# Up, down and gate projections as nine phases of Strassen block products

## What was changed

The up projection becomes four phases of 1024 x 1024 (a quarter of the hidden features each), the down projection four more, in turn with them, and the gate projection a ninth. Each phase is one level of the Strassen-Winograd scheme on 2 x 2 blocks (512 x 512 of the weights, 512 x 528 of the activations): seven block products, called steps, in place of eight. A step has four pairs of output tiles; a pair is one output tile of 128 features in two banks of 264 tokens, with 4 k-tiles and three matmuls each. GpSimd forms the sums of weight blocks (S1 to S4) and most sums of activation blocks; ScalarE rounds every operand, VectorE takes the rests and combines the products. x is normalised ahead of the product (`xn`), and the square of the relu is taken in place. The embedding product moves ahead of the first phase; its result goes to device memory and is read back for the gate. All loops of these stages are unrolled.

```diff
+PHASES, STEPS, PAIRS = 9, 7, 4
+P1, P2, P6, P7, P4, P5, P3 = range(STEPS)
+LEAD, W_RING, T_RING = 3, 4, 3
+BLOCK_OF = {P1: "11", P2: "12", P6: "11", P7: "11", P4: "22", P5: "21", P3: "12"}
...
@@ GpSimd: sums of blocks, in this order in each phase
+            def make_s2(ph):
+                for j in range(PAIRS):
+                    pool.wait_ge(wr_lo_ready, nth(ph, P1, j) + 1)
+                    pool.wait_ge(s1_ready, PAIRS * ph + j + 1)
+                    pool.tensor_tensor(cols_of("11", j), cols_of("21", j), cols_of("11", j), ALU.subtract)\
+                        .then_inc(s2_ready, 1)
...
+                make_s2(ph)
+                if ph not in (0, GATE):
+                    g = first + P6
+                    for c in range(2):
...
+                            pool.tensor_tensor(piece(t_raw, g, c), quarter(xn, 0, 1, c), quarter(xn, 0, 0, c), ALU.subtract)\
+                                .then_inc(t_part, 1)
...
+                            pool.tensor_tensor(piece(t_raw, g, c), quarter(xn, 1, 1, c), piece(t_raw, g, c), ALU.subtract)\
+                                .then_inc(t_raw_ready, 1)
+                make_s4(ph)
...
+                for c in range(2):
+                    buf = a if is_down(ph) else xn
+                    pool.tensor_tensor(piece(t_raw, g, c), quarter(buf, 1, 1, c), quarter(buf, 0, 1, c), ALU.subtract)\
+                        .then_inc(t_raw_ready, 1)
+                make_s3(ph)
+                if not is_down(ph):
+                    g = first + P4
...
@@ VectorE: the rests, and the results of an up phase
+            def lo_of_w(q):
+                dve.wait_ge(wr_hi_ready, q + 1)
+                dve.tensor_tensor(wr_lo[q % W_RING][:, :, :], w_source(q), wr_hi[q % W_RING][:, :, :], ALU.subtract)\
+                    .then_inc(wr_lo_ready, 1)
...
+                dve.tensor_tensor(piece(t_lo, g, c), t_source(g, c), piece(t_hi, g, c), ALU.subtract)\
+                    .then_inc(t_lo_ready, 1)
...
+                if s == P7:
+                    dve.tensor_tensor(in_a(HK + j, 1), bank, in_a(j, 1), ALU.add).then_inc(free, 1)
+                if s == P4:
+                    dve.tensor_tensor(in_a(HK + j, 0), bank, in_a(j, 1), ALU.add).then_inc(free, 1)
+                    rectify(ph, s, j, in_a(HK + j, 0))
...
@@ TensorE: the embedding product, then all steps
+            for f in range(NCH * KT):
+                n, c = divmod(f, NCH)
+                if f < 2 * NCH:
+                    pe.wait_ge(p_free, 2 * NCH if f else NCH + 1)
+                else:
+                    pe.wait_ge(emb_free, f - 2 * NCH + 1)
...
+                product(banks[:, f % 6, 0:CH], pw_in, pp_in, terms).then_inc(emb_full, 1)
...
+            for q in range(nth(PHASES, 0, 0)):
+                g, j = divmod(q, PAIRS)
+                ph, s = divmod(g, STEPS)
...
+                    pe.wait_ge(bank_free[j], frees_before(g, j))
...
+                pe.wait_ge(wr_lo_ready, q + 1)
+                fresh = s in (P1, P6, P7, P5) or alone(ph, s, j)
+                for c in range(2):
+                    if j == 0:
+                        pe.wait_ge(t_lo_ready, 2 * g + c + 1)
+                    for k in range(HK):
+                        for p, (w, x) in enumerate(((wr_hi, t_hi), (wr_hi, t_lo), (wr_lo, t_hi))):
+                            ins_ = pe.matmul(banks[:, 2 * j + c, 0:QC], w[q % W_RING][:, k, :],
+                                             x[g % T_RING][:, k, c * QC:(c + 1) * QC],
+                                             start=(fresh and k == 0 and p == 0), stop=(k == HK - 1 and p == 2),
+                                             skip_group_check=True)
+                ins_.then_inc(prod_full, 1)
```

More of the change, by code:

```diff
@@ L47 @@
 FF = 4 * D
-BLK = 4
-NBLK = FF // P // BLK
+HT = NT // 2
+QC = NT // 4
+HK = KT // 2
+HW = HK * P
 EPS = 1e-6
@@ L176, in plan_aux, with nth, is_down, alone @@
     return plan, uses
+PHASES, STEPS, PAIRS = 9, 7, 4
+P1, P2, P6, P7, P4, P5, P3 = range(STEPS)
+LAST_DOWN, GATE = PHASES - 2, PHASES - 1
+LEAD, W_RING, T_RING = 3, 4, 3
+BLOCK_OF = {P1: "11", P2: "12", P6: "11", P7: "11", P4: "22", P5: "21", P3: "12"}
+def nth(ph, s, j):
+    return (STEPS * ph + s) * PAIRS + j
+def is_down(ph):
+    return ph % 2 == 1
+def alone(ph, s, j):
+    return (ph, s, j) in ((LAST_DOWN, P3, 0), (GATE, P2, 0))
+def frees_before(g, j):
+    extra = (g >= STEPS * LAST_DOWN + P3) + (g >= STEPS * GATE + P2) if j == 0 else 0
+    return g + extra
+def frees_after(ph, s, j):
+    return frees_before(STEPS * ph + s, j) + 1
+def plan_raw():
+    raw = {}
+    for ph in range(PHASES):
+        for s in (P6, P7) if is_down(ph) else (P6, P7, P4, P5):
+            if s == P6 and ph in (0, GATE):
+                continue
+            for c in range(2):
+                raw[STEPS * ph + s, c] = len(raw) + 1
+    return raw
+RAW_AT = plan_raw()
 def hybrid_step(nc, ins, outs):
@@ L301, in hybrid_step @@
     state_nat = place("state_nat", [2 * DEC_B, CW], F32, o_at)
-    cursor[0] = region
-    xg_hi = place("xg_hi", [P, KT, NT], F32R)
-    xg_lo = place("xg_lo", [P, KT, NT], F32R)
+    raw_at = region
+    raw = {}
+    cursor[0] = raw_at
+    for b in ("11", "12", "21", "22"):
+        raw[b] = place(f"raw{b}", [P, HK, HW], F32)
+    a_at = cursor[0]
+    a = place("a", [P, KT, NT], F32)
+    p_nat = place("p_nat", [P, NX, PLE], F32, a_at)
+    pw_hi = place("pw_hi", [P, 2, D], F32R, a_at + 4 * NX * PLE)
+    pw_at = a_at + 4 * NX * PLE + 8 * D
+    pw_raw = place("pw_raw", [P, 2, D], F32, pw_at)
+    pw_lo = place("pw_lo", [P, 2, D], F32R, pw_at)
+    sq_sum2, sq_new2, root2, rstd2 = (a[:, n, HT:NT] for n in range(4))
+    cursor[0] = region + 8 * KT * NT
+    assert a_at + 4 * KT * NT <= cursor[0]
     xt = place("xt", [P, KT, NT], F32)
@@ L326, in hybrid_step @@
[L326 to L329, removed]
-    assert cursor[0] <= region
[L331 to L336, removed]
+    y_blk = [place(f"y_blk{n}", [P, HT + SQ // 2], F32, raw_at + (0 if n < 3 else 3 * 4 * HK * HW) + n % 3 * 4 * (HT + SQ // 2))
+             for n in range(6)]
@@ new lines, in hybrid_step @@
+    w_st_at = act_at - 4 * (NT + CH) - 3 * 8 * D
+    cursor[0] = w_st_at
+    w_ring_at = [cursor[0]] + [p_at + 8 * HK * P * n for n in range(W_RING - 1)]
+    cursor[0] += 8 * HK * P
+    wr_hi = [place(f"wr_hi{n}", [P, HK, P], F32R, at_) for n, at_ in enumerate(w_ring_at[1:] + w_ring_at[:1])]
+    wr_lo = [place(f"wr_lo{n}", [P, HK, P], F32R, at_ + 4 * HK * P) for n, at_ in enumerate(w_ring_at[1:] + w_ring_at[:1])]
+    u2 = place("u2", [P, PAIRS, HT], F32)
+    xn = place("xn", [P, KT, NT], F32)
@@ new lines, in hybrid_step @@
+    assert cursor[0] >= act_at
+    t_at = cursor[0]
+    t_hi, t_lo, t_raw = [], [], []
+    for n in range(T_RING):
+        t_hi.append(place(f"t_hi{n}", [P, HK, HT], F32R))
+        t_raw.append(place(f"t_raw{n}", [P, HK, HT], F32, cursor[0]))
+        t_lo.append(place(f"t_lo{n}", [P, HK, HT], F32R))
+    assert cursor[0] <= region
+    slot_bytes = 8 * HK * HT
+    emb_st = place("emb_st", [P, 2, NT], F32, t_at + slot_bytes)
+    rstd = place("rstd", [P, NT], F32, t_at + slot_bytes + 8 * NT)
@@ L350, in hybrid_step @@
         wlo_ready = sem("wlo_ready")
-        pw_landed = [sem(f"pw_landed{s}") for s in range(2)]
+        pw_landed = sem("pw_landed")
         pw_hi_ready = sem("pw_hi_ready")
@@ L438, in hybrid_step @@
         late_free = sem("late_free")
[L439 to L443, removed]
         p_turned = sem("p_turned")
         p_hi_ready = sem("p_hi_ready")
+        p_free = sem("p_free")
+        root_done = sem("root_done")
         emb_full = sem("emb_full")
-        gate_ready = sem("gate_ready")
+        emb_free = sem("emb_free")
+        emb_stored = [sem(f"emb_stored{s}") for s in range(2)]
+        emb_landed = {b: sem(f"emb_landed{b}") for b in ("11", "12", "21", "22")}
+        raw_landed = {b: sem(f"raw_landed{b}") for b in ("11", "12", "21", "22")}
+        s1_ready = sem("s1_ready")
+        s2_ready = sem("s2_ready")
+        s3_ready = sem("s3_ready")
+        s4_ready = sem("s4_ready")
+        wr_hi_ready = sem("wr_hi_ready")
+        wr_lo_ready = sem("wr_lo_ready")
+        x_ready = sem("x_ready")
+        t_part = sem("t_part")
+        t_raw_ready = sem("t_raw_ready")
+        t_own_part = sem("t_own_part")
+        t_own_ready = sem("t_own_ready")
+        t_hi_ready = sem("t_hi_ready")
+        t_lo_ready = sem("t_lo_ready")
+        prod_full = sem("prod_full")
+        bank_free = [sem(f"bank_free{j}") for j in range(PAIRS)]
+        a_first_ready = sem("a_first_ready")
+        a_ready = sem("a_ready")
+        a_t1_ready = sem("a_t1_ready")
+        a_t4_ready = sem("a_t4_ready")
+        x2_summed = sem("x2_summed")
+        x2_squared = sem("x2_squared")
+        sums2 = sem("sums2")
+        ones2_full = sem("ones2_full")
+        root2_inverted = sem("root2_inverted")
+        z_ready = sem("z_ready")
+        gated = sem("gated")
```

(320 more changed lines are left out.)

641 lines of the change are left out of this document (276 added, 365 removed).

## What the kernel has to compute

```python
x = x + mixed @ w_o                                       # 1024 x 1024
hm = rmsnorm(x, g_mlp_norm)
x = x + jnp.square(jax.nn.relu(hm @ w_up)) @ w_down       # 1024 x 4096, 4096 x 1024
gate = jax.nn.sigmoid(rmsnorm(x, g_ple_norm) @ w_ple_gate)  # 1024 x 1024
x = x + gate * (p @ w_ple)                                # 256 x 1024
```

## Where the time went without the edit

| | |
|---|---|
| time, median of 3 (lowest to highest) | 1307.13 us (1306.19 to 1307.47) |
| span of the profiled execution | 1304.3 us |
| TensorE busy | 1277.6 us (98%), 8,264 matmuls |
| VectorE busy | 724.4 us (56%) |
| ScalarE busy | 400.0 us (31%) |
| GpSimd busy | 154.8 us (12%) |
| chain that ended last | TensorE 79%, of it accumulator products 71% |

### Its profile

How to read it: one execution, slowest core, us unless ns; L and a number is a source line. 1 busy time by engine, 2 the same in 40 slices (tenths; PEclk the granted TensorE clock), 3 DMA queues, 4 the chain that set the end, 5 groups by cost and what they waited for, 6 DMA issues and landing times.

```text
span 1304.3 us, 21538 instructions
## 1 busy us (share of the span) xinstructions
PE 1277.6 (98%) x8264; PEld 1266.6 (97%) x8264; DVE 724.4 (56%) x1308; ACT 400.0 (31%) x803; POOL 154.8 (12%) x210
## 2 busy tenths in 40 slices
PE   5999999999999999999999999999999999999998
PEld 5999999899999999999999999999999999999998
DVE  5666586774765664453453443443543535588554
ACT  6575465555543321120110110111211102253121
POOL 2312342311322200000000000000000000051000
PEclk9999999999999999999999999999999999999999
DMA  8421011011232213111111111111111111111432
GB/s 216 144 67 37 17 39 36 19 38 50 55 93 58 70 55 89 34 49 49 49 48 48 36 45 48 48 48 48 47 37 44 48 48 49 39 44 48 85 73 51
DMA packets 138231, 73.22 MB, mean 56 GB/s; under 512 B 33612, under 2 KB 136712, under 8 KB 138154
## 3 DMA queue, kind: packets, MB, share of 16 engines
q1 hardware_dynamic: 137562, 70.47, 20.1%
q0 software_dynamic: 592, 1.93, 0.5%
q10 hardware_dynamic: 16, 0.00, 0.0%
HBM read 67.79 MB, written 5.54 MB: 56 GB/s over the span
## 4 chain that ended last, share of the span: by engine, by line
PE 79%; DVE 2%; issue 1%; ACT 1%; POOL 0%; DVEq 0%; ACTq 0%; POOLq 0%
PE acc L1782 71%; PE aux L1782 5%; PE aux L1797 1%; PE aux L1922 1%; PE aux L1872 0%; PE aux L2032 0%; DVE prob L1445 0%; PE aux L1841 0%; DVE conv L1532 0%; DVE ropea L1402 0%; DVE conv_rstd L1499 0%; ACT xg_hi L1215 0%; DVE xt L1618 0%; DVE xt L1612 0%; PE aux L1939 0%
## 5 line engine op out<-in xcount | busy, mean ns | idle before, releaser
L1782 PE MATMUL acc<-xg_hi,w_hi 128*128 128x352 f32 x960 | 310.3, 323 | 0.0
L1782 PE MATMUL acc<-xg_hi,w_lo 128*128 128x352 f32 x960 | 307.9, 321 | 0.0
L1782 PE MATMUL acc<-xg_lo,w_hi 128*128 128x352 f32 x960 | 307.8, 321 | 0.0
L1782 PE MATMUL acc<-a_hi,w_hi 128*128 128x352 f32 x768 | 247.7, 323 | 0.0
L1782 PE MATMUL acc<-a_lo,w_hi 128*128 128x352 f32 x768 | 246.1, 321 | 0.0
L1782 PE MATMUL acc<-a_hi,w_lo 128*128 128x352 f32 x768 | 245.9, 320 | 0.0
L1665 DVE TENSOR_TENSOR xt<-acc,xt 128x352 f32<-128x352 f32 x192 | 100.4, 523 | 178.6 <-PE acc L1782 177.6
L949 ACT ACTIVATE w_hi<-w_st 128x1024 fp32r<-128x1024 f32 x98 | 103.0, 1051 | 284.8 <-PE acc L1782 282.0
L1782 PEld LDWEIGHTS acc<-xg_lo,w_hi 128*128 128x128 f32 x960 | 180.4, 188 | 0.2
L1782 PEld LDWEIGHTS acc<-xg_hi,w_hi 128*128 128x128 f32 x960 | 180.1, 188 | 0.2
L1782 PEld LDWEIGHTS acc<-xg_hi,w_lo 128*128 128x128 f32 x960 | 180.2, 188 | 0.0
(11 more groups left out here) (215 smaller groups left out, 1623.4 us busy)
## 6 DMA issues: line engine op xcount, KB each, us to landing
w_st<-in_w_up SPq DMA_DIRECT2D x32, 512.0 KB, 4.0
w_st<-in_w_down SPq DMA_DIRECT2D x32, 512.0 KB, 3.5
w_st<-in_w_in SPq DMA_DIRECT2D x18, 512.0 KB, 3.9
w_st<-in_w_o SPq DMA_DIRECT2D x8, 512.0 KB, 3.8
w_st<-in_w_ple_gate SPq DMA_DIRECT2D x8, 512.0 KB, 3.8
x_nat<-in_x_prompt SPq DMA_DIRECT2D x11, 352.0 KB
x_col<-in_x_prompt SPq DMA_DIRECT2D x8, 484.0 KB
out<-y_blk SPq DMA_DIRECT2D x28, 128.0 KB, 2.3
```

What stands on the lines that cost most here:

```text
L1782: ins_ = pe.matmul(out, w[a][cols], x[b][tile_], start=(k == 0 and p == 0), stop=(k == len(terms) - 1 and p == 2))
```

## On the chip

The kernel now needs 4.0% more time.

The kernel became slower: 1359.18 us (median of 4 runs, 1357.34 to 1359.99) against 1306.66 us before on the same chip, a ratio of 1.040 (95% interval 1.039 to 1.042).

What follows compares the result with a forecast made beforehand. TensorE was taken to bound the kernel where the change acts. Cheaper matmuls remove 61 to 91 us, say 76; waits add 5 us and 5 to 10 us: 1,242 us expected, between 1,215 and 1,272.

Steps and rivals of the forecast that it cites:

- fits: In an 84 us phase: VectorE gets about 59 us, GpSimd up to 49, ScalarE about 40; all fit if no operand comes late.
- The way to the slower side: At the 63 steps: GpSimd's ordered sums deliver operands 2 us late, 126 us of waits, near 1,357 us; slower given 0.09.
- The price of a matmul: In the nine phases: a matmul of 264 columns takes 122 to 127 ns, so 6,048 take 738 to 768 us.
- the gain of pace: In the nine phases: cheaper matmuls remove 61 to 91 us, say 76, from about 829 us of old products.
- The waits around it: TensorE waits: 5 us for the embedding operand's split, 5 to 10 us around the second normalisation and the longer tail.
- The split of the embedding operand: At the embedding product, which itself only moves: 5 us allowed for TensorE waiting while its operand is split.
- the second normalisation: Hand-overs around the second normalisation, together with the longer tail at the end: 5 to 10 us allowed.

## Looking back

### Why the prediction was wrong

**The main cause.** The change puts sums of weight and activation blocks on GpSimd, whose sources lie in SBUF, beside VectorE subtractions whose two sources lie in SBUF too, and the two wait for each other, one instruction at a time: where both always have work, a subtraction of 512 elements goes from 683 to 1,361 ns, a GpSimd sum of 512 from about 1,300 to 1,887. With these sums cut to 8 elements, and all else kept, the kernel takes 1267.4 us in place of 1359.2; with GpSimd kept busy for the lengths of undisturbed sums on arithmetic that moves nearly no data, it takes 1268.6. So these 92 us are the price of the two engines sharing, more than the 53 us by which the kernel became slower. With longer arithmetic, a little longer than the lengthened sums, it takes 1296.0. So about 63 us of the 92 go with the slowed VectorE, and up to 29 with GpSimd's lengthened sums arriving late, if the two add up.

**The step that failed** was the judgement that VectorE's and GpSimd's new work "fits" in a phase, because VectorE's was put at 59 us of 84 and GpSimd's at up to 49. The prices were right for each engine alone: with the sums cut, the two subtractions took 702 and 1,266 ns, and VectorE was busy for 71% of the 620 us in which TensorE ran without a gap (440.3 us), where 59 of 84 had been forecast. But VectorE's had been read where GpSimd did nothing, and were then used where it is busy about 60% of the time (427.0 of 700 us): VectorE was then busy for 647.2 of those 700 us, and in strict order it delivered operands late 35 times, for 61.3 us of TensorE's waits (3.9 us with the sums cut). Waits also cost clock. From 780 to 800 us, after a wait of 4.7 us, the granted clock is 0.92 and TensorE starts 155 matmuls; where it had not waited the clock was 1.00, with 167. After the longest wait in the phases, of 11.7 us, two matmuls start 0.22 us apart (at 1264.61 us) in place of 0.12: the lower of its two levels, 1.2 GHz for 2.4. The starts of the matmuls divide the loss: from the first to the last of the phases the kernel takes 852 us, and 761 with the sums cut. Of the 91 us between them about 69 are gaps of TensorE and 21 are matmuls that start 0.2 us or more apart; the others follow each other at the same pace in both kernels.

**The way to the slower side** that the prediction named, GpSimd's sums delivering operands 2 us late at each of 63 steps, near 1,357 us, met the time by luck and not the mechanism. GpSimd alone would have been in time: kept busy as long as undisturbed sums, without their data, it left the kernel at 1268.6 us.

**The price of a matmul was right, a little too dear.** 122 to 127 ns were forecast for 264 columns. Undisturbed they start every 120 ns in the best stretches, and every 121.5 ns over 620 us with the sums cut (5,101 matmuls). So 6,048 take 735 us, where 829 us had been put for the old products, and the gain of pace is 94 us, not 76.

**The waits around it were sized too small.** This can be read from the kernel whose GpSimd sums were cut to 8 elements, which ends 39 us under the kernel before by its span (1265.3 against 1304.3). Of the 94 us, four losses take about 55:

- Ahead of the phases, the loads of the embedding operand and its weight go into the queue before a slice of x that the output projection needs. TensorE waits 12.6 us for that slice. The next stage starts at 455.9 us, where it started at 445.3 before: 10.6 us, not foreseen. The queue of the kernel after in order of time (start, length of the issue, line) shows it:

```profile
371.48 1.01 SPq L843 DMA_DIRECT2D p_nat<-in_p_prompt  x2
372.53 0.41 SPq L843 DMA_DIRECT2D p_nat<-in_p_sample  x1
372.98 0.42 SPq L844 DMA_DIRECT2D pw_raw<-in_w_ple  x1
373.44 0.99 SPq L739 DMA_DIRECT2D w_st<-in_w_o  x1
374.48 10.21 SPq L814 DMA_DIRECT2D x_col<-in_x_prompt  x2
```

  Issuing the slice takes 10.21 us there, against about 1.0 elsewhere. This was seen in the traces and not tried by a run of its own.
- The split of the embedding operand: the stage runs from 455.9 to 484.5 us, 28.6 us for about 23 us of products, so 5.6 us. Forecast was 5.
- The phases take from 484.5 to 1245.3 us, 761 us for 735 us of matmuls: 26 us, nearly all around the second normalisation. With the sums cut, the two stretches

```profile
486.00:1106.00 620.00, 619.67 (x5101) 619.12 (x5100) 440.29 (x567) 268.24 (x375) 93.67 (x192) 1.00 0.16 51
1106.00:1245.00 139.00, 121.82 (x944) 119.69 (x943) 122.27 (x154) 57.40 (x85) 27.69 (x35) 0.95 0.25 69
```

  show TensorE without a gap in the first and, in the second, with 944 matmuls, about 115 us of work in 139. There it waits in turn for sums of squares, the root, its reciprocal (3.36 us on VectorE) and eight slices of normalised x.
- The end: from the last matmul to the end of the span it is 20 us, where it was 6 before, because for each of the last pairs VectorE adds, multiplies, adds and transposes in order. For this and the second normalisation 5 to 10 us had been allowed; it was some 40.

### What to carry to other kernels

A price read where another engine was silent holds only there: before work is given to GpSimd, look at which VectorE instructions will run beside it and where their sources lie. Additions with one source in PSUM kept their price next to GpSimd; subtractions with both in SBUF doubled, because each may have to wait for the end of a whole GpSimd instruction. And where a queue of dependent engines is to be kept just ahead of TensorE, measure cause and lateness apart, by keeping the helper engine busy without data.

### What the runs showed of the hardware

- VectorE and GpSimd took turns, where both sources of VectorE's instruction lay in SBUF: each of the 166 slowed subtractions ended a fixed time after a GpSimd instruction had ended, 0.55 us for 512 elements and 1.11 to 1.12 us for 1,056, a little under their 0.68 and 1.25 us alone. Where both always had work this made subtractions of 512 elements about 2.0 times (1,361 against 683 ns) and sums about 1.45 times as long (1,887 against about 1,300 ns).
- The length of the GpSimd instruction alone did not slow VectorE: GpSimd powers of 1.9 and 3.1 us on 8 and 16 elements per partition left its subtractions at 706 and 1,249 ns.
- Matmuls of 264 columns followed each other every 120 to 122 ns, those of 352 every 159 to 160 ns, both at a granted clock of 1.00: about 0.44 ns for each column more, with a weight load beside every one.
